# Order of the first projection groups of a hybrid attention and recurrent layer: both recurrent halves alternate, the first queries follow alone

## The edit

`xr0` and `xr1` alternate by two chunks from the first chunk on, and the eight chunks of `q0` follow as one run; everything from `k0` on keeps its place. The pieces of x are split at the chunks of `xr0` that need them (`X_C`), that is in two of each four chunks. The loads of x move in the order of loads, and the last of them grows from six tiles to eight. `HALVED` lists the blocks that are loaded in two halves. The places of the small steps are set anew.

```diff
-ORDER = chunks("xr0") + by_pairs("xr1", "q0") + by_pairs("k0", "yr0") + by_pairs("k1", "yr1") + by_pairs("v0", "q1")
+ORDER = by_pairs("xr0", "xr1") + chunks("q0") + by_pairs("k0", "yr0") + by_pairs("k1", "yr1") + by_pairs("v0", "q1")
...
-XSS_C = LAST["xr0"] + 3
+XSS_C = LAST["xr0"] + 2
 OWN_C = XSS_C + 2
+X_C = {AT["xr0", i]: i for i in range(KC)}
 LAM_C, BIAS_C = LAST["xr0"] + 5, LAST["xr0"] + 6
-RNN_C = [OWN_C + 2, LAST["xr1"] + 3]
-CONV_C = [RNN_C[0] + 1, RNN_C[0] + 19]
+RNN_C = [OWN_C + 3, OWN_C + 8]
+CONV_C = [RNN_C[0] + 1, RNN_C[0] + 17]
...
-KEY_LAG = [11, 6]
+KEY_LAG = [15, 9]
...
-SUM_C = (KC // 2 + 1, KC, KC + 1, KC + 2)
+SUM_C = (AT["xr0", KC // 2] + 1, *(LAST["xr0"] + n for n in (1, 2, 3)))
...
-OPENS = {... "R8": LAST["xr0"] + 4, "R9": LAST["xr0"] + 4,
+OPENS = {... "R8": LAST["xr0"] + 6, "R9": LAST["xr0"] + 6,
...
-HALVED = [("xr0", 0), ("xr0", 1), ("xr0", 2), ("d1", KF // KT // 2 - 1)]
+HALVED = [("xr0", 0), ("xr1", 0), ("xr0", 1), ("d1", KF // KT // 2 - 1)]
 
-X_LOADS = {1: (2, 4), 2: (4, 6), 3: (6, 8), 4: (8, 10), 5: (10, KD)}
+X_LOADS = {1: (2, 4), 4: (4, 6), 5: (6, 8), 6: (8, KD)}
...
-                    if c == (OWN_C if i == 0 else LAST["xr1"]) + LEAD:
+                    if c == (OWN_C + LEAD, RNN_C[0] + 3)[i]:
                         to_tok(f"xr{i}", "x")
...
-                if 0 < c < KC:
-                    act.wait_ge(x_in[X_LOAD_OF[c]], 16)
-                    split_input(c, pair(srcT, c), x_hi, "attn_norm")
-                if 1 <= c <= KC:
-                    square_x(c - 1)
+                if c and c in X_C:
+                    act.wait_ge(x_in[X_LOAD_OF[X_C[c]]], 16)
+                    split_input(X_C[c], pair(srcT, X_C[c]), x_hi, "attn_norm")
+                if c - 1 in X_C:
+                    square_x(X_C[c - 1])
```

More of the change, by code:

```diff
@@ L190 @@
           "W0": 12.875, "W1": 20.875, **{f"X{n}": 28.875 + 8 * n for n in range(4)}}
-OPENS = {**{f"R{n}": -1 for n in (0, 1, 2, 3, 4, 5, 6, 7, 10, 14, 15)}, "R8": LAST["xr0"] + 4, "R9": LAST["xr0"] + 4,
+OPENS = {**{f"R{n}": -1 for n in (0, 1, 2, 3, 4, 5, 6, 7, 10, 14, 15)}, "R8": LAST["xr0"] + 6, "R9": LAST["xr0"] + 6,
          "R16": GATE_C[1] + HALF, "R11": OT_C[1] + 1, "R12": OT_C[1] + 1, "R13": XQ_C + 2,
          **{n: LAST["xv"] for n in ("W0", "W1", "X0", "X1", "X2", "X3")}}
-HALVED = [("xr0", 0), ("xr0", 1), ("xr0", 2), ("d1", KF // KT // 2 - 1)]
-X_LOADS = {1: (2, 4), 2: (4, 6), 3: (6, 8), 4: (8, 10), 5: (10, KD)}
+HALVED = [("xr0", 0), ("xr1", 0), ("xr0", 1), ("d1", KF // KT // 2 - 1)]
+X_LOADS = {1: (2, 4), 4: (4, 6), 5: (6, 8), 6: (8, KD)}
 X_LOAD_OF = [0] + [n + 1 for n, (a, b) in enumerate(X_LOADS.values()) for _ in range(a, b, KT)]
@@ L1579, in _ @@
                     dve.tensor_tensor(lo_of(c), raw_of(c), w_hi[:, n % RING].bitcast(F32), ALU.subtract).then_inc(lo_ready, KT)
-                if 0 < c < KC:
-                    split_input(c, pair(srcT, c), x_hi, x_lo, "attn_norm")
+                if c and c in X_C:
+                    split_input(X_C[c], pair(srcT, X_C[c]), x_hi, x_lo, "attn_norm")
                 steps(c)
```

## The computation

```python
h = rmsnorm(x, attn_norm[l])
proj = h @ w_in[l]
q, k, v, xr, yr = jnp.split(proj, [ATTN_WIDTH, 2 * ATTN_WIDTH, 3 * ATTN_WIDTH,
                                   3 * ATTN_WIDTH + RNN_WIDTH], axis=-1)
...
h_rnn = rg_lru_branch(xr, conv_w[l], conv_b[l], gate_a_w[l], gate_a_b[l], gate_x_w[l],
                      gate_x_b[l], rg_lambda[l])
o_rnn = rmsnorm(h_rnn * jax.nn.gelu(yr), rnn_out_norm[l])
x = x + jnp.concatenate([o_attn, o_rnn], axis=-1) @ w_out[l]
```

## Where the time went without the edit

| | before |
|---|---|
| median of 3 runs | 625.55 us (624.53 to 626.28) |
| the profiled execution | 624.04 us, span 622.2 us on the slowest core |
| TensorE matmul busy | 533.0 us (86%) |
| VectorE, ScalarE, GpSimd busy | 182.0, 186.3, 56.4 us |
| moved by DMA | 198.72 MB, mean 319 GB/s |

### Profiler output for the unedited kernel

The page is one execution under the profiler, slowest core; times in us unless marked ns, Lnnn a source line. Parts: engine busy times, 40 slices in busy tenths (PEclk is TensorE's granted clock), DMA queues, the critical chain, the costliest instruction groups (busy, mean ns, idle before and its releaser), DMA issues.

```text
span 622.2 us, 6240 instructions; the slowest of 8 cores (616.3 to 622.2 us)
## 1 busy us (share of the span) xinstructions
PE 533.0 (86%) x2462; PEld 277.6 (45%) x2462; DVE 182.0 (29%) x284; ACT 186.3 (30%) x311; POOL 56.4 (9%) x71
## 2 busy tenths in 40 slices
PE   5799999999999999999899999676676676776675
PEld 3576666666676666565634444122122121221211
DVE  3594458276653883254140000000000000000000
ACT  5555594775445772234221111000000010000000
POOL 1121021102311340013020000000000000000000
PEclk9989999999999999999999999999999999999979
DMA  8999999999586799999999999999999999999995
GB/s 231 308 332 339 331 323 328 331 336 335 210 293 221 262 327 347 334 338 345 335 333 321 344 345 342 324 334 328 348 337 343 330 325 340 347 342 335 337 321 193
DMA packets 29670, 198.72 MB, mean 319 GB/s; under 512 B 3352, under 2 KB 4248, under 8 KB 6600
## 3 DMA queue, kind: packets, MB, share of 16 engines
q1 hardware_dynamic: 28224, 195.31, 93.5%
q0 software_dynamic: 752, 2.27, 1.4%
q10 hardware_dynamic: 664, 0.73, 0.3%
HBM read 197.38 MB, written 0.92 MB: 319 GB/s over the span
## 4 chain that ended last, share of the span: by engine, by line
PE 54%; DMA 40%; issue 1%; SPq 1%; DVE 1%; ACT 1%; POOL 1%; ACTq 0%; DVEq 0%
DMA raw_R<-in_w_gate_up 20%; PE acc L714 20%; PE acc L702 10%; PE acc L704 9%; PE acc L703 9%; DMA raw_X<-in_w_gate_up 6%; DMA raw_X<-in_w_down 6%; DMA raw_R<-in_w_down 5%; DMA raw_R<-in_w_in 3%; PE aux L733 1%; PE acc L727 1%; PE aux L744 1%; PE aux L789 1%; PE aux L814 1%; PE aux L790 1%
## 5 line engine op out<-in xcount | busy, mean ns | idle before, releaser
L714 PE MATMUL acc<-raw_R,x2T 128*64 128x512 f32 x544 | 126.4, 600 | 35.6 <-DMA raw_R<-in_w_gate_up 35.6
L702 PE MATMUL acc<-w_hi,xT 128*128 128x512 f32 x252 | 104.6, 415 | 4.8 <-DVE xT L1235 4.8
L704 PE MATMUL acc<-w_hi,xT 128*128 128x512 f32 x252 | 99.5, 395 | 0.0
L703 PE MATMUL acc<-w_lo_R,xT 128*128 128x512 f32 x252 | 99.4, 394 | 0.0
L1579 DVE TENSOR_TENSOR w_lo_R<-raw_R,w_hi 128x1024 fp32r<-128x1024 f32 x63 | 78.8, 1263 | 63.7 <-ACT w_hi L1210 63.6
L714 PEld LDWEIGHTS acc<-raw_R,x2T 128*64 128x64 f32 x544 | 35.9, 136 | 115.6 <-issue 69.9
L1553 DVE TENSOR_TENSOR hT<-gate,acc 128x256 f32<-128x256 f32 x11 | 4.6, 422 | 228.3 <-ACT gate L1184 228.3
L1210 ACT ACTIVATE w_hi<-raw_R 128x1024 fp32r<-128x1024 f32 x63 | 64.5, 1048 | 16.4 <-DMA raw_R<-in_w_in 9.6
L702 PEld LDWEIGHTS acc<-w_hi,xT 128*128 128x128 f32 x252 | 47.7, 189 | 32.8 <-issue 14.3
L1179 ACT ACTIVATE accs<-acc,rs 128x512 f32<-128x512 f32 x22 | 15.1, 687 | 148.0 <-PE acc L714 142.6
L704 PEld LDWEIGHTS acc<-w_hi,xT 128*128 128x128 f32 x252 | 47.6, 189 | 10.9
(11 more groups left out here) (209 smaller groups left out, 413.0 us busy)
## 6 DMA issues: line engine op xcount, KB each, us to landing
raw_R<-in_w_gate_up SPq DMA_DIRECT2D x64, 1024.0 KB, 33.1
raw_R<-in_w_in SPq DMA_DIRECT2D x37, 1024.0 KB, 25.5
raw_R<-in_w_out SPq DMA_DIRECT2D x16, 1024.0 KB, 9.3
raw_X<-in_w_gate_up SPq DMA_DIRECT2D x16, 1024.0 KB, 33.9
raw_R<-in_w_down SPq DMA_DIRECT2D x16, 1024.0 KB, 33.8
raw_W<-in_w_gate_up SPq DMA_DIRECT2D x8, 1024.0 KB, 33.6
raw_R<-in_xk_w SPq DMA_DIRECT2D x4, 1024.0 KB, 5.7
raw_R<-in_xv_w SPq DMA_DIRECT2D x4, 1024.0 KB, 12.7
```

Of the source, the lines that this page charges most:

```text
L702: pe.matmul(to, x_h, hi[:, k, :], start=first, stop=False)
L703: pe.matmul(to, x_h, lo[:, k, :], start=False, stop=False)
L704: mm = pe.matmul(to, x_l, hi[:, k, :], start=False, stop=last)
L714: mm = pe.matmul(bank(g)[k * T:(k + 1) * T, :], stationary(g, tiles[n]), raw_of(c)[:, k, :], start=i == 0, stop=n >= len(tiles) - KT)
```

## Measured

The kernel needs nearly the same time, 0.34% less.

The changed kernel takes 622.90 us (median) against 625.29 us of the kernel before; the ratio is 0.9966, with a 95% interval of 0.9953 to 0.9978. By this ratio that is about 2.1 us faster (1.4 to 2.9). The profiled execution took 621.92 us, with a span of 620.0 us on core 7, the slowest.

The account below looks back on a forecast made before the run. TensorE was taken to bound the kernel until 230 us, the weight stream from there to the end. Terms: 4.8 + 1.7 - 1.5 = 5.0 us, less a clock dip: 4.2 us, giving 621.3 us, range 618 to 625.

Parts of the forecast that it names:

- The gain at the start: First eight chunks: x needed at half the pace, so nearly all of 4.8 us and most of 1.7 us go.
- waits for the split of x: At the start, TensorE waits 4.8 us in four places for VectorE's half; nearly all expected to go.
- a lowered clock: Ten microseconds after the last wait, at 32.01 us, clock granted at 0.83: about 1.7 us, most expected to go.
- It does reach the end: Before 230 us, a microsecond gained by TensorE frees buffers a microsecond earlier and should arrive at the end whole.
- the price: Behind xr1: the chain has only about 10 us of cheap q0 matmuls to hide behind; 1 to 2 us of waits.
- a clock dip elsewhere: No place given: a little taken off the 5.0 us sum, leaving 4.2 us.
- The way to the other side: Later key steps and bunched recurrent steps on ScalarE delay weight splits, some 8 us; about 628 us; chance of slower 0.11.

## Looking back

### Why the prediction was right in its direction, and too large

**The gain at the start came, as large as said less a little.** I had added 4.8 us of waits for the split of x and 1.7 us of a lowered clock, from the slowest core alone. Over eight cores the ninth wide chunk (a wide chunk is one whose weights are used for all 256 tokens) starts 5.7 us earlier (31.93 us for 37.64). The waits were 3.7 to 4.8 us over the cores (mean 4.2), of which 0.6 us are left in the changed kernel, and two of the eight, at clock 1.00 in their first 35 us, had no lowered clock to lose. The cause I gave, that x is needed at half the pace, is only part of it: with x loaded and split at the old pace under the new order, the chunk starts at 34.4 us on the mean of four cores, where it is 37.2 us before and 31.9 us after. Some half of the gain is the pace of x, by one execution whose cores lie 5 us apart, and the rest comes with the new order of the chunks, in which TensorE seldom needs the piece being split.

**It does reach the end.** TensorE is the limit until about 230 us; what it has gained at 180 us (2.5 us) it still has at the last wide chunk (2.5 us), and the measured ratio of 0.9966 means 2.1 us. In the kernel with `q0` among the last chunks of `xr1` 3.6 us at the last wide chunk were 3.9 us of time. So in these two a microsecond of TensorE there is about a microsecond of the kernel. With the gates one chunk later it was less: 1.5 us at the last wide chunk of its one trace, and 0.3 us of time (at most 1.1); why is open.

**The step that failed is the size of the price.** I had put 1.5 us on the new waits behind `xr1`, by looking at `q0`'s eight chunks alone. It was 3.2 us: the stretch from the ninth to the 41st wide chunk went from 142.2 to 145.5 us on the mean of eight cores. That is the main cause of a gain of 2.1 us where 5.7 were won. The 0.8 us that I took off for a clock dip elsewhere had nothing behind it: from 40 to 180 us the clock was 1.00 on all eight cores. It made the forecast of 4.2 us come nearer by luck, since my own terms gave 5.0 us. In the kernel before, ScalarE could move `xr0` to the token tile at 51.1 us and convolve at 57.6 us, while TensorE still had wide `xr1` chunks to do. In the changed kernel the sums over x end only with the last chunks of both halves, ScalarE stands idle for 11.8 us, and the same work begins at 57.2 and 67.2 us. ScalarE's timeline, core 5 before:

```profile
51.10 1.27 ACT L935 ACTIVATE tok<-acc,rs 128x512 f32<-128x512 f32 x2
57.64 2.08 ACT L977 ACTIVATE xc<-xrT,cols 128x256 f32<-128x256 f32 x4
```

and core 7 after:

```profile
57.21 1.27 ACT L936 ACTIVATE tok<-acc,rs 128x512 f32<-128x512 f32 x2 [11.79 <-POOL rs L562]
63.17 1.27 ACT L936 ACTIVATE tok<-acc,rs 128x512 f32<-128x512 f32 x2 [1.66 <-PE aux L745]
64.33 1.05 ACT L1211 ACTIVATE w_hi<-raw_R 128x1024 fp32r<-128x1024 f32 x1
67.18 2.08 ACT L978 ACTIVATE xc<-xrT,cols 128x256 f32<-128x256 f32 x4
```

On the mean of eight cores the row factors come at 55.3 us for 45.9, the first half's convolution at 66.1 us for 56.2 and the second half's at 105.9 us for 96.8. The whole recurrent chain starts nine to ten microseconds later, and TensorE, which is ahead by 5.7 us, runs into it: on the slowest core it waits 1.05 us at `k0`'s first chunk, 0.53 for the convolution, 0.49 and 0.57 for ScalarE's reads, 0.76 for a weight split at 98 us and 0.66 at the second half's first gate at 112 us, 4.06 us in all (4.25 on the mean of eight cores; the kernel before has no wait there). The stretch is only 3.2 us longer; that the rest comes back because TensorE changes less often between wide and own chunks is argued, not shown.

**What the price is made of.** It is a chain and not a sum of small waits, by the stretch of cores 0 to 3, which takes 142.3 us before and 145.5 us after. With `xr1`'s move put behind `k0`'s first weight split, `k0` started 1.1 us sooner and the stretch still took 145.6 us. With the gates one chunk later three waits vanished and the one at the second half's first gate grew to 3.3 us on the slowest core, because the second half's convolution needs the buffer that the first half's scan frees, and TensorE now came to it sooner; the stretch took 147.1 us and the kernel gained nothing (ratio 0.9995). There the clock did the greater harm: on the two of eight cores where it was not lowered behind this wait the stretch took 144.8 us. About a third of the price lies in the places of `q0` and the last chunks of `xr1`: with `q0` among the last four chunks of `xr1`, and the alternation kept for the first eight chunks, where x is short, the stretch took 144.3 us and the time was 3.9 us below that of the kernel before (ratio 0.9938, 0.9918 to 0.9959). The other two thirds remain in that kernel too, though its row factors come 4.1 us sooner: its first convolution comes only 0.3 us sooner, behind the move of `xr1` and `k0`'s first weight splits in ScalarE's program. Whether other places of these steps and of the first half's gates would win it back was not tried.

**The way to the other side came in part.** I had feared that the later key steps and the bunched recurrent steps on ScalarE would cost some 8 us. The later key steps alone, in the kernel before, left the stretch at 142.0 us, for 142.3. The bunched recurrent steps do hold up weight splits: they are the price above, but 3.2 us of it and not 8.

### What to carry to other kernels

When an input is short at the start, reuse it at once for a second group of outputs, but only as long as it is short: the alternation of the first eight chunks brought the whole start gain, and that of the second half held back the row sums (by 4.1 us) and, with the places of `q0`, cost about a third of the price. Cheap chunks in one run cover little: eight of them pass in some 8 us, and a chain through three engines stands behind them. Before a gain on the limiting engine is counted in full, look at how far ahead the other engines' chain is at that point, for the engine that was sped up will run into it; and take the gain from the mean of the cores, not from the slowest.

### What the runs showed of the hardware

A weight split on VectorE takes 1.22 us, but 2.86 us when it starts beside GpSimd's mask of `xc`: in the kernel before the mask began at 88.99 us and took 2.40 us, and the split began at 89.62. Timeline of core 5 before:

```profile
88.99 2.40 POOL L605 TENSOR_TENSOR xc<-xc,valid 128x1024 f32<-128x1024 f32 x1
...
89.62 2.86 DVE L1579 TENSOR_TENSOR w_lo_R<-raw_R,w_hi 128x1024 fp32r<-128x1024 f32 x1 [1.11 <-ACT w_hi L1210]
```

The split ends 1.1 us behind the mask's end, nearly as if it had only begun then. The Trainium skill, SBUF — State Buffer, section "SBUF: two separate sides", calls the port pair that the two engines share "an exclusive lock, not a bandwidth split", which holds up a VectorE operation with two SBUF inputs while GpSimd reads SBUF; the trace agrees. In the kernel before it cost nothing, since TensorE did not wait there. In the changed kernel, core 7, two splits beside the mask took 3.88 us, and the wait of 0.76 us behind them is one of the six:

```profile
94.90 2.40 POOL L606 TENSOR_TENSOR xc<-xc,valid 128x1024 f32<-128x1024 f32 x1
95.65 3.88 DVE L1580 TENSOR_TENSOR w_lo_R<-raw_R,w_hi 128x1024 fp32r<-128x1024 f32 x2 [5.87 <-ACT w_hi L1211]
...
98.45 0.50 PE L703 MATMUL acc<-w_hi,xT 128*128 128x512 f32 x1 [0.76 <-DVE w_lo_R L1580]
```

The longer waits were also followed by a lowered clock, though not each of them. Behind a wait of 6.5 us, in the kernel with `q0` among `xr1` whose first gate stood ahead of `k0`, the mean granted clock from 60 to 80 us was 0.83 (core 2), and with the gates one chunk later it was 0.83 from 100 to 120 us behind a wait of 3.3 us (core 7). But in that kernel, waits of 2.57 and 2.65 us on two cores left it at 1.00, where 2.53 us on another did not. The changed kernel's own waits, at most 1.05 us on core 7, left it at 1.00.
